# Modulation accumulators summed over the partitions on VectorE instead of by TensorE transposes

## The diff under test

The eight transposes on TensorE and the reduction from PSUM are gone. VectorE reduces `quad_acc` in one instruction that transposes 32x32 blocks: for each of the four groups of 32 partitions it sums over the group's partitions, so that 32 blocks of 32 columns come out as 32 values in each of 128 partitions (`quad_reduce`, at the start of the next step). After the second unit, `quad_fold` adds the four groups: the upper 64 partitions are copied down and added, then 32 of 64 are copied down, and four additions on 32 partitions write the sums to their places in `modv`. The products of the next quad wait for the reduction.

```diff
@@ buffers and semaphores @@
+    quad_cols = small("quad_cols", [P, 4, 32])
...
+    quad_folded = sem("quad_folded")
+    quad_moved = sem("quad_moved")
@@ VectorE: quad_products @@
                 if k == 0:
-                    dve.wait_ge(quad_turned, q)
+                    at_least(dve, quad_folded, 3 * (q - START_QUADS) - 2)
@@ VectorE @@
         def quad_reduce(q):
 
+            n = q - START_QUADS
+            dve.wait_ge(quad_step, 16 * n + 16)
+            dve.tensor_reduce(quad_cols[:, 0, :], quad_acc[:, :, :].rearrange("p s (b c) -> p (s b) c", c=32), AX.X, ALU.add,
+                              apply_transpose=True).then_inc(quad_folded, 1)
+
+        def quad_fold(q):
+
+            n = 3 * (q - START_QUADS)
+            dve.wait_ge(quad_folded, n + 1)
+            dve.wait_ge(quad_summed, q)
+            dve.tensor_copy(quad_cols[0:64, 1, :], quad_cols[64:P, 0, :]).then_inc(quad_folded, 1)
+            dve.wait_ge(quad_folded, n + 2)
+            dve.tensor_tensor(quad_cols[0:64, 2, :], quad_cols[0:64, 0, :], quad_cols[0:64, 1, :], ALU.add).then_inc(quad_folded, 1)
+            dve.wait_ge(quad_folded, n + 3)
+            dve.tensor_copy(quad_cols[0:32, 3, :], quad_cols[32:64, 2, :]).then_inc(quad_moved, 1)
+            dve.wait_ge(quad_moved, q - START_QUADS + 1)
             flat = modv[:, :, :, :, :].rearrange("p g a k s -> p (g a k s)")
-            dst = flat[:, bass.ds(8 * q, 8)].rearrange("p (u s) -> p s u", s=2)
-            src = psum[:, 5:8:2, :].rearrange("p s (u r) -> p s u r", r=P)
-            dve.wait_ge(quad_turned, q + 1)
-            dve.tensor_reduce(dst, src, AX.X, ALU.add).then_inc(quad_summed, 1)
+            for j in range(4):
+                dst = flat[32 * j:32 * j + 32, bass.ds(8 * q, 8)].rearrange("p (u s) -> p s u", s=2)
+                a, b = (quad_cols[0:32, i, :].rearrange("p (s u j) -> p j s u", s=2, j=4)[:, j] for i in (2, 3))
+                ins = dve.tensor_tensor(dst, a, b, ALU.add)
+            ins.then_inc(quad_summed, 1)
@@ VectorE: dve_gemm, step @@
                 for u in range(n_units):
                     t = ph.start + u + ph.stride * i
+                    if u == 0 and quad_before(ph, i, first) is not None:
+                        quad_reduce(quad_before(ph, i, first))
...
                     if u == 1 and quad_before(ph, i, first) is not None:
-                        quad_reduce(quad_before(ph, i, first))
+                        quad_fold(quad_before(ph, i, first))
@@ TensorE @@
-        def pe_acc_turn(q):
-
-            pe.wait_ge(quad_step, 16 * (q - START_QUADS) + 16)
-            pe.wait_ge(quad_summed, q)
-            for s in range(2):
-                for u in range(4):
-                    ins = pe.transpose(bank[5 + 2 * s][:, u * P:u * P + P], quad_acc[:, s, u * P:u * P + P], ident)
-            ins.then_inc(quad_turned, 1)
@@ TensorE: pe_gemm, step @@
-                    if u == 0 and quad_before(ph, i, first) is not None:
-                        pe_acc_turn(quad_before(ph, i, first))
```

## What the kernel has to compute

```python
D_MODEL = 1024; DEPTH = 2; N_MOD = 9

for l in range(DEPTH):
    m = (jax.nn.silu(c) @ w_mod[l] + b_mod[l]).reshape(B, N_MOD, D_MODEL)
    mc = (jax.nn.silu(c_ctx) @ w_mod[l] + b_mod[l]).reshape(1, N_MOD, D_MODEL)

    x = ffn_sublayer(x, m, 0, norm_g[l, 0], ffn_w_in[l, 0], ffn_w_out[l, 0])
    xc = ffn_sublayer(xc, mc, 0, norm_g[l, 0], ffn_w_in[l, 0], ffn_w_out[l, 0])
    ...

def mod_norm(x, m, i, g):
    return rms_norm(x, g) * (1 + m[:, 3 * i + 1, None]) + m[:, 3 * i, None]

def ffn_sublayer(x, m, i, g, w1, w2):
    return x + HALF_STEP * m[:, 3 * i + 2, None] * swiglu(mod_norm(x, m, i, g), w1, w2)
```

## The kernel as it stood

| | |
|---|---|
| device time, median of 3 | 2654.72 us |
| profiled execution, its own time | 2655.22 us |
| its span in the profile | 2653.3 us |
| TensorE (PE) busy | 2592.1 us, 98% |
| weight load of TensorE (PEld) busy | 2311.4 us, 87% |
| VectorE (DVE) busy | 1817.5 us, 68% |
| ScalarE (ACT) busy | 1123.9 us, 42% |
| GpSimd (POOL) busy | 374.5 us, 14% |
| PE's share of the chain that ended last | 87% |
| DVE's share of that chain | 7% |
| granted TensorE clock, mean | 0.995 |

### Profiler output for the unedited kernel

The page is one execution under the profiler, slowest core; times in us unless marked ns, Lnnn a source line. Parts: engine busy times, 40 slices in busy tenths (PEclk is TensorE's granted clock), DMA queues, the critical chain, the costliest instruction groups (busy, mean ns, idle before and its releaser), DMA issues.

```text
span 2653.3 us, 44114 instructions
## 1 busy us (share of the span) xinstructions
PE 2592.1 (98%) x16790; PEld 2311.4 (87%) x16790; DVE 1817.5 (68%) x2599; ACT 1123.9 (42%) x1747; POOL 374.5 (14%) x352
## 2 busy tenths in 40 slices
PE   6999999999999999999999999999999999999998
PEld 4888889779888889888887899988999998899998
DVE  4888876566868578677455655675677777657876
ACT  3222233344222234222243544555656565565655
POOL 2101011042101011000020300210021121002111
PEclk8999999999999999999999999999999999999999
DMA  8565643124545445455332456544566654355664
GB/s 276 183 191 190 190 145 113 57 62 139 165 147 164 145 133 161 141 167 164 89 96 80 128 171 184 167 131 118 153 184 176 183 172 141 110 164 176 180 183 121
DMA packets 654241, 400.61 MB, mean 151 GB/s; under 512 B 11978, under 2 KB 615034, under 8 KB 653946
## 3 DMA queue, kind: packets, MB, share of 16 engines
q1 hardware_dynamic: 651232, 394.21, 49.1%
q0 software_dynamic: 1824, 3.29, 0.7%
q10 hardware_dynamic: 1018, 0.80, 0.1%
HBM read 397.21 MB, written 1.05 MB: 150 GB/s over the span
## 4 chain that ended last, share of the span: by engine, by line
PE 87%; DVE 7%; ACT 3%; issue 2%; ACTq 0%; DMA 0%; POOL 0%; DVEq 0%; POOLq 0%
PE psum L2362 18%; PE psum L2364 18%; PE psum L2363 18%; PE psum L2484 4%; PE psum L2485 4%; PE psum L2486 4%; PE psum L2160 3%; PE psum L2162 2%; PE psum L2161 2%; DVE w_lo L1298 2%; PE psum L2328 2%; PE psum L2329 2%; PE psum L2330 2%; PE psum L2590 1%; PE psum L2547 1%
## 5 line engine op out<-in xcount | busy, mean ns | idle before, releaser
L1298 DVE TENSOR_TENSOR w_lo<-raw,w_hi 128x1024 fp32r<-128x1024 f32 x609 | 767.1, 1260 | 364.8 <-ACT w_hi L920 361.0
L920 ACT ACTIVATE w_hi<-raw 128x1024 fp32r<-128x1024 f32 x609 | 639.4, 1053 | 411.0 <-PE psum L2364 259.0
L2362 PE MATMUL psum<-H_hi,w_hi 128*128 128x256 f32 (+1 forms) x2128 | 715.9, 336 | 6.5 <-issue 2.5
L2364 PE MATMUL psum<-H_lo,w_hi 128*128 128x256 f32 (+1 forms) x2128 | 712.8, 335 | 0.0
L2363 PE MATMUL psum<-H_hi,w_lo 128*128 128x256 f32 (+1 forms) x2128 | 712.5, 335 | 0.0
L2362 PEld LDWEIGHTS psum<-H_hi,w_hi 128*128 128x128 f32 x2128 | 404.1, 190 | 48.4 <-POOL H_lo L2060 3.0
L2364 PEld LDWEIGHTS psum<-H_lo,w_hi 128*128 128x128 f32 x2128 | 404.0, 190 | 40.8
L2363 PEld LDWEIGHTS psum<-H_hi,w_lo 128*128 128x128 f32 x2128 | 404.2, 190 | 39.8
L1351 DVE SCALAR_TENSOR_TENSOR quad_acc<-quad_ring,c_pad,quad_acc 128x512 f32<-128x512 f32 x448 | 359.8, 861 | 0.0
L2000 POOL TENSOR_TENSOR G_lo<-g,G_hi 128x512 f32 (+3 forms) x132 | 155.2, 1175 | 1374.6 <-ACT G_hi L1047 1080.8
L2484 PE MATMUL psum<-H_hi,w_hi 128*128 128x256 f32 (+1 forms) x960 | 300.3, 313 | 2.4 <-ACT U L1197 2.4
(11 more groups left out here) (261 smaller groups left out, 4020.4 us busy)
## 6 DMA issues: line engine op xcount, KB each, us to landing
raw<-ffn_w_in SPq DMA_DIRECT2D x176, 512.0 KB, 4.7
raw<-w_in SPq DMA_DIRECT2D x148, 512.0 KB, 3.9
quad_ring<-w_mod SPq DMA_DIRECT2D x66, 1024.0 KB, 5.2
raw<-w_up SPq DMA_DIRECT2D x88, 512.0 KB, 3.9
raw<-ffn_w_out SPq DMA_DIRECT2D x64, 512.0 KB, 4.4
raw<-w_out SPq DMA_DIRECT2D x32, 512.0 KB, 3.5
raw<-w_down SPq DMA_DIRECT2D x32, 512.0 KB, 3.7
raw<-ffn_w_out SPq DMA_DIRECT2D x32, 384.0 KB, 3.2
```

What stands on the lines that cost most here:

```text
L920: act.activation(w_hi[:, slot, :], raw[:, slot, :], ACT.Copy).then_inc(hi_done, 1)
L1298: dve.tensor_tensor(w_lo[:, slot, :], raw[:, slot, :], w_hi[:, slot, :].bitcast(F32), ALU.subtract).then_inc(lo_done, 1)
L2362: pe.matmul(o, wh, xh[:, k, 0:width], start=k == 0, stop=False)
L2364: ins = pe.matmul(o, wh, xl[:, k, 0:width], start=False, stop=k == kk - 1)
```

## On the chip

The edit saved 1.2% of the run time.

The changed kernel takes 2624.29 us, the median of 4 runs (2624.0 to 2625.21), against 2655.55 us for the kernel before beside it: 31.3 us less, a ratio of 0.9884 with a 95% interval of 0.9871 to 0.9896. The span of the profiled execution went from 2653.3 to 2622.5 us.

A forecast was written before the change was run, and what follows sets the result against it. TensorE was taken as the bound from about 70 to 1285 us. The sum was 2654.7 us, less 28.5 for the transposes of 32 quads, plus 1 for losses at phase borders: 2627 us, range 2620 to 2638.

The forecast's parts named there:

- The size of TensorE's part: Between about 70 and 1285 us, dropping a quad's eight transposes saves 0.89 us net, 28.5 us for 32 quads.
- VectorE's new work costs nothing: In a gated step, VectorE's net 1.2 us more a quad fits its 2.82 us idle before the SiLU product.
- The forecast of 0.7 us: VectorE's idle time left in a gated step: 2.82 us less 0.89 (shorter step) and 1.2 (added work).
- Losses at phase borders: Time lost where phases meet, put at 0 to 3 us; residual phases have over 3 us idle in some units.
- the strongest other case: Transposing reduction takes 4.9 us, not 1.2; VectorE needs about 24.3 us a gated step; end near 2706 us; slower: 0.06.

## Review

### Why the prediction was right

The change made the kernel 31.3 us faster (2655.55 to 2624.29 us), where 2627 us was forecast within 2620 to 2638. The main cause is the time that eight transposes of each of 32 quads took in the stream of TensorE, the engine that sets the end from 60 to 1285 us. With eight transposes of the identity put back ahead of the same steps, read by nobody and with VectorE's new work as it is, the kernel took 2655.28 us, as before (ratio 1.000, 0.999 to 1.0009). With seven of the eight left out of the kernel before, and nothing else touched, it took 2630.89 us.

- **The size of TensorE's part.** It was taken from the pace of the gated steps (four units of 24 matmuls each, with one quad riding along; 22.65 us with the eight transposes, 21.76 us without), 0.89 us a quad and 28.5 us in all, and not from the busy column. Measured between an instruction ahead of the first sum and one behind the last: 29.6 us, 0.93 us a quad. The busy column's 33.3 us (1.04 us a quad) would have been too much, since records of pipelined matmuls overlap: a transpose is recorded with 273 ns, and leaving out seven of eight shortened the step by 0.72 us, 0.10 us each.
- **VectorE's new work costs nothing.** Right. The transposing reduction was estimated at 1.2 us and took 1.236; the seven small operations at 0.165 us each and took 0.170 to 0.183. In all 1.27 us more a quad, 1.2 forecast. VectorE's wait in a gated step went from 2.82 to 1.08 us. The forecast of 0.7 us left out another 0.41 us of idle time in the same step, ahead of a low part of the weights. With its new work taken away the step stayed 21.76 us and the kernel took 2623.51 us, and behind the last quad its trace and that of the changed kernel were as far apart as ahead of the first, within 0.02 us. The Trainium skill, page "Vector Engine (DVE) Microarchitecture Reference", section 3.8, says of the 32x32 transpose that it is pipelined to sustain one element per cycle per lane. The trace agrees in so far as the blocks' transposes cost next to nothing: 1.236 us for 1024 elements per partition against 1.216 us for the plain reduction of as many from PSUM.
- **Losses at phase borders, put at 0 to 3 us, 1 us in the sum.** None showed: the lead of the changed kernel grew by 0.93 us a quad, more than the 0.89 us of the gated steps.
- **What the sum did not have.** 1.3 us of the difference between the profiled executions lies ahead of the first quad, in the start-up, where the granted clock was 0.86 in the kernel before and 0.91 in the changed one. With the transposes put back the start-up was as short (63.19 us to the first product with the SiLU, 63.45 in the changed kernel, 64.73 before), and over all kernels run here it varied by 2.2 us, so no run ties this part to the change, and it is counted as chance. It, the larger cost of a quad (1.1 us) and the loss that did not come (1 us) all point the same way, and so the gain was 31.3 us where about 28 was forecast.
- **The price of the strongest other case.** It was said that a reduction at a quarter of the rate would end near 2706 us. This was wrong. With the reduction done four times, which stands for it, the kernel took 2644.91 us, still below the kernel before. Two steps of that price failed. The time of a step was put at 24.3 us and was 23.1 us: one of GpSimd's two subtractions in a step now fell beside reductions, which kept their length, where in the kernel before two multiply-adds beside it took 2.45 us instead of 1.41 (below). And the excess over TensorE was charged to every quad, though VectorE works ahead: where gated phases alternate with phases without products, it fell 1.2 to 1.3 us a step behind and caught up, and TensorE lost nothing from 1042 us to behind the last quad. Of the 21.4 us between the profiled executions, 18.0 us were lost in the first feed-forward part, where 14 steps with quads follow each other; 1.7 us lie in the start-up and 1.8 us behind the last quad.

### What to carry to other kernels

Where one engine is busy throughout, small helper work on it costs what it adds to the pace of the step, so measure the step with and without it and don't add up its records. Before moving it to an engine with idle time, ask for two margins: the idle time in the step, and how far that engine may fall behind, and for how many steps, before the busy one waits.

### What the runs showed of the hardware

A sum over partitions is within VectorE's reach. The Trainium skill, page "VectorE: DVE Perf Modes", section "Why `tensor_reduce` can't reduce along partition axis", says that the lanes have no path across and that such a sum is not possible there. Here the reduction with transposed 32x32 blocks summed over groups of 32 partitions in 1.236 us for 128x1024 elements, and copies from partitions 64 to 127 down to 0 to 63 took 0.177 us, so the measurement decides.

VectorE's operations lengthened unequally beside GpSimd. That GpSimd is the cause is read from the overlap in time; no kernel was run without its work. In the changed kernel one of its subtractions runs at this time:

```profile
1181.83 1.29 POOL L2022 TENSOR_TENSOR G_lo<-g,G_hi 128x512 f32 x1 [3.92 <-ACT G_hi L1050]
```

The two scalings of the accumulators that start at 1182.05 us then take 1.75 us instead of the 0.88 us that they take where no such work overlaps them (over all quads 735 ns in the mean, 483 ns before). In the kernel before the same GpSimd work fell beside the multiply-adds, which were the longer there: 861 ns in the mean then, 814 ns now. Together the two groups took 388.0 us before and 382.8 us now, so a cost changed its place more than it went. With four reductions GpSimd's subtraction fell among them:

```profile
1048.94 1.29 POOL L2026 TENSOR_TENSOR G_lo<-g,G_hi 128x512 f32 x1 [3.94 <-ACT G_hi L1050]
```

The three reductions from 1047.89 us on took 3.49 us, their usual length (1.211 us in the mean), and the scalings took 482 ns: the reduction was not lengthened. Where an operation stands against GpSimd's thus moved VectorE's step by about 1 us, which I had not expected.
